# Fused attention and pooling block on eight cores: keys tiles loaded five tiles ahead, splits moved in two engine queues

**Trace summary.** The page is one execution under the profiler, slowest core; times in us unless marked ns, Lnnn a source line. Parts: engine busy times, 40 slices in busy tenths (PEclk is TensorE's granted clock), DMA queues, the critical chain, the costliest instruction groups (busy, mean ns, idle before and its releaser), DMA issues.

```text
span 328.8 us, 3867 instructions; the slowest of 8 cores (321.3 to 328.8 us)
## 1 busy us (share of the span) xinstructions
PE 300.6 (91%) x1500; PEld 185.6 (56%) x1500; DVE 143.3 (44%) x214; ACT 102.0 (31%) x160; POOL 18.3 (6%) x23
## 2 busy tenths in 40 slices
PE   2899999990966998999999999999989999999996
PEld 2678656440811654667577676433457777777331
DVE  2699615295025649711566310495313333331100
ACT  4798101515104511526533310503521111110200
POOL 3494000000000000000000000000000000000000
PEclk9998999886696997999999999988999999999999
DMA  6999999999043382936547557799999999999501
GB/s 154 312 260 276 321 269 355 320 328 336 30 137 121 129 293 90 297 91 251 183 159 286 158 176 257 200 310 329 335 334 341 335 295 305 350 333 351 209 9 55
DMA packets 23153, 79.59 MB, mean 242 GB/s; under 512 B 2704, under 2 KB 3344, under 8 KB 22544
## 3 DMA queue, kind: packets, MB, share of 16 engines
q1 hardware_dynamic: 23136, 79.36, 74.5%
HBM read 78.82 MB, written 0.52 MB: 241 GB/s over the span
## 4 chain that ended last, share of the span: by engine, by line
PE 73%; DMA 19%; DVE 3%; ACT 2%; SPq 1%; issue 0%; DVEq 0%
PE ps L352 73%; DMA raw<-in_w_tiles 12%; DMA e_raw<-in_w_tiles 7%; ACT w_hi L664 2%; DVE w_lo L917 1%; SPq L294 1%; SPq L301 1%; DVE small L1077 0%; DVE g L999 0%; DVE rot L998 0%; DVE kn L1055 0%; ACT sq L727 0%; DVE pool_gate L1116 0%; DVE attn_gate L1118 0%; ACT pool_gate L805 0%
## 5 line engine op out<-in xcount | busy, mean ns | idle before, releaser
L352 PE MATMUL ps<-xt_hi,w_hi 128*128 128x512 f32 x128 | 43.9, 426 | 6.2 <-ACT w_hi L670 4.8
L352 PE MATMUL ps<-raw,own_h 128*64 128x512 f32 x168 | 43.5, 651 | 0.0
L352 PE MATMUL ps<-xt_lo,w_hi 128*128 128x512 f32 x128 | 42.1, 412 | 0.6 <-DVE xt_lo L928 0.6
L352 PE MATMUL ps<-xt_hi,w_lo 128*128 128x512 f32 x128 | 42.0, 411 | 0.0
L917 DVE TENSOR_TENSOR w_lo<-raw,w_hi 128x1024 fp32r<-128x1024 f32 x15 | 18.3, 1223 | 39.4 <-ACT w_hi L664 39.3
L352 PEld LDWEIGHTS ps<-xt_hi,w_hi 128*128 128x128 f32 x128 | 25.1, 205 | 18.4 <-ACT w_hi L670 5.1
L1129 DVE TENSOR_SCALAR z_st<-ps,vecs 128x512 f32<-128x512 f32 x16 | 12.0, 750 | 45.0 <-PE ps L352 45.0
L664 ACT CAST w_hi<-raw 128x1024 fp32r<-128x1024 f32 x15 | 15.7, 1045 | 49.5 <-DMA raw<-in_w_tiles 49.5
L352 PEld LDWEIGHTS ps<-xt_lo,w_hi 128*128 128x128 f32 x128 | 25.6, 201 | 7.0 <-DVE xt_lo L928 1.4
L352 PEld LDWEIGHTS ps<-xt_hi,w_lo 128*128 128x128 f32 x128 | 25.5, 200 | 6.3 <-DVE w_lo L917 0.8
L352 PE MATMUL ps<-at_hi,xs_hi 128*128 128x512 f32 x64 | 26.6, 416 | 0.0
(11 more groups left out here) (143 smaller groups left out, 353.1 us busy)
## 6 DMA issues: line engine op xcount, KB each, us to landing
raw<-in_w_tiles SPq DMA_DIRECT2D x95, 512.0 KB, 9.2
e_raw<-in_w_tiles SPq DMA_DIRECT2D x34, 512.0 KB, 19.3
xt_raw<-in_x_cols SPq DMA_DIRECT2D x16, 256.0 KB, 5.7
xs_raw<-in_x_slices SPq DMA_DIRECT2D x4, 1024.0 KB, 23.1
halo<-in_x_halo SPq DMA_DIRECT2D x1, 640.0 KB, 21.6
raw<-in_w_first SPq DMA_DIRECT2D x4, 128.0 KB, 5.3
consts<-in_consts SPq DMA_DIRECT2D x1, 512.0 KB, 14.5
x_own<-in_x_own SPq DMA_DIRECT2D x1, 512.0 KB, 22.2
```

The lines of the kernel that those rows point to most:

```text
L352: return nc.tensor.matmul(dst, lhs, rhs, start=start, stop=stop, skip_group_check=True)
```

**Timings so far.**

| | before |
|---|---|
| time, median of 3 runs | 332.66 us (330.74 to 361.02) |
| profiled execution: its time, span of its slowest core | 330.63 us, 328.8 us |
| spans of the cores | 321.3 to 328.8 us |
| TensorE busy (PE) | 300.6 us, 91% |
| VectorE, ScalarE busy | 143.3 us, 102.0 us |
| bytes read and written, mean rate | 79.59 MB, 242 GB/s |
| chain that ended last | PE 73%, DMA 19%, DVE 3%, ACT 2% |

**Computes.**

```python
# SEQ=512, D_MODEL=2048, heads=8 (two of 64 each), all float32
h = rms_norm(x, norm_w)
proj = h @ w_in                                  # 2048 x 6144
q, k, v, g_a, u_p, g_p = jnp.split(proj, 6, axis=-1)   # in effect: six parts of 1024
attn = diff_attention(q, k, v, ...)              # norm of q and k, rope, two softmaxes, p0 - lam * p1, times v, norm
pool = multiscale_pool(u_p, w_pool, pool_scale)  # centred means over 2, 4, 8, 16 rows, then a 256 x 256 matmul a group
mixed = concat([attn * silu(g_a), pool * silu(g_p)])
return x + mixed @ w_out
```

**Change tried.** The tiles keep their order of use, but the order of loading is now a list of its own, `LOADS`. From K4 on, a keys tile is loaded about five places ahead of its place of use (K5 is the eighth load and not the thirteenth; K8 the 26th and not the 31st; K2, K3 and K4 keep or nearly keep their places), and the other tiles stand at most one place later. Slots, the waits for slots and the counts of landings follow the order of loading. The halo rows are loaded behind tile K5, so they too are loaded earlier, with the three waits that stand ahead of them. On ScalarE `split_hi(6)` moves behind the logarithm and exponential of the first keys round, `split_hi(8)` behind the copy of the queries and their squares, and `split_hi(9)` behind the second round's exponential. On VectorE `split_lo` of tiles 6, 7 and 9 moves behind more of the norm and rotation work. The arithmetic is unchanged.

```diff
-X_AFTER = {}
+def load_order():
+    order = list(range(STEPS))
+    for T in range(1, K_TILES - 1):
+        order.remove(K_AT[T + 1])
+        order.insert(order.index(K_AT[T]) + 1 if T < ROUNDS else order.index(K_AT[T] + 1), K_AT[T + 1])
+    return order
+
+LOADS = load_order()
+LOAD_AT = {n: m for m, n in enumerate(LOADS)}
...
-SLOT = [slot_of(n) for n in range(STEPS)]
+SLOT = [slot_of(LOAD_AT[n]) for n in range(STEPS)]
...
-            return raw_in[SLOT[n]], 16 * len([m for m in range(1, n + 1) if SLOT[m] == SLOT[n]])
+            return raw_in[SLOT[n]], 16 * len([m for m in LOADS[1:LOAD_AT[n] + 1] if SLOT[m] == SLOT[n]])
...
             def load_tile(n):
-                before = [m for m in range(n) if SLOT[m] == SLOT[n]]
+                before = [m for m in LOADS[:LOAD_AT[n]] if SLOT[m] == SLOT[n]]
...
-                elif n >= E0:
+                elif LOAD_AT[n] >= E0:
...
+            load_tile(at(4))
             load_tile(at(3, 1))
-            load_tile(at(4))
...
-            for n in range(at(4, 1), STEPS):
+            for n in LOADS[LOAD_AT[at(3, 2)] + 1:]:
                 load_tile(n)
...
# ScalarE
             split_hi(5)
             lambdas()
             rstd(slice(0, NS), 1)
-            split_hi(6)
             k_log(0)
             k_exp()
+            split_hi(6)
+            k_high(0)
             split_hi(7)
-            k_high(0)
             square_halo()
-            split_hi(8)
             copy_own(Q_BANK, 0, AT["Q", KT - 1], 0)
             q_square()
-            split_hi(9)
+            split_hi(8)
             k_square(1)
             q_norm()
             rstd(slice(ST, ST + 1), 2)
+            q_high()
             k_log(1)
-            q_high()
             k_exp()
+            split_hi(9)
             split_hi(10)
...
# VectorE
-            split_lo(6)
             k_root(0)
+            split_lo(6)
             k_norm(0)
             k_partner()
             k_cos()
             k_sin()
-            split_lo(7)
             k_rotated()
             k_low(0)
             lam_sign()
+            split_lo(7)
             halo_mean()
             split_lo(8)
             k_copy(1)
             q_means()
-            split_lo(9)
             q_newton()
             q_scale()
+            q_rotate()
             scaled_band()
+            q_low()
             k_means(1)
-            q_rotate()
-            q_low()
+            split_lo(9)
             split_lo(10)
```

More of the change, by code:

```diff
@@ L1161, in _ @@
             tables()
+            k_root(0)
             split_lo(6)
-            k_root(0)
             k_norm(0)
```

**Effect.** The edit saved 6.3% of the run time.

| | before | after |
|---|---|---|
| time, median of 4 executions | 331.70 us (330.66 to 361.02) | 310.49 us (309.29 to 312.06) |
| ratio after to before, 95% interval | | 0.9373 [0.9303, 0.9443] |
| span of the slowest core in the profiled execution | 328.8 us | 307.5 us |
| TensorE busy; rest of the span | 300.6 us; 28.2 us | 289.3 us; 18.2 us |
| mean granted clock, by core | 0.943 to 0.957 | 0.989 to 0.994 |

A forecast was written before the change was run, and what follows sets the result against it. The prediction took TensorE to bound the kernel (busy 300.6 of 328.8 us). It summed 13.9 (stops) + 1.5 (smaller waits) + 4 (clock) - 3 (transfers, halo) = 16.4 us saved, from 332.66 to about 316 us, between 310 and 324.

The forecast's parts named there:

- two stops of TensorE behind splits in ScalarE's queue: TensorE's waits for the queries copy (7.5 us, behind K8's split) and second-round squares (6.4 us, behind K9's) should go: 13.9 us.
- smaller terms: Beside the stops: 1.5 us from smaller waits, 4 us of clock regained, 3 us taken off for transfers and halo waits.
- moved forward as a block: Everything behind the stops, including the last keys tile and the opening of the 16 further slots, moves forward together.
- The low clock behind them: TensorE runs slowly for some microseconds after each stop (granted clock 0.74 and 0.86 there); 4 us estimated back.
- The going of two small waits: Most of TensorE's smaller waits of 0.8 and 1.0 us should go, counted as 1.5 us.
- the 3 us taken off for the full transfers: Up to 82 us transfers fill the engines (share 0.99); earlier keys tiles and halo push queries tiles back: 3 us lost.
- The halo's earlier place: Part of the 3 us taken off: earlier halo delays queries tiles, and its three waits can stop the load queue.
- The danger that the prediction named: TensorE waits for queries tiles and K9's late split, so waits only move: about 330 us; chance within 2% 0.07.

**Why the prediction was right, and where its sum was off.**

The prediction was 316 us, between 310 and 324, with 16.4 us saved. Measured were 310.49 us, 0.5 us inside the low edge of the range, and 21.2 us saved. The mechanism, two stops of TensorE behind splits in ScalarE's queue, was right; its smaller terms missed, as told below.

**The main cause.** In the kernel before TensorE stood still for 7.5 us and then for 6.4 us (5.6 to 8.0 and 4.3 to 6.4 us by core). Neither stop was for its own data: it waited for small ScalarE work (the copy of the queries, the squares of the second keys round) that stood in an in-order queue behind splits whose tiles had not landed. ScalarE's split of K8 started at 80.31 us and that of K9 at 99.71 us; with the change they no longer hold anything up, both waits are gone, and TensorE also loses no clock behind them. With a stop of 7.86 us put back into the changed kernel the span rose by 9.3 us, which is the stop and 1.74 us of half clock.

**The second stop came in part from the first.** The prediction counted two stops side by side. In the trace of the kernel before, the chain runs from the end of the first stop at 81.89 us through TensorE's matmuls to 93.7 us, then through the load of K9 (5.95 us) and its split to the squares that TensorE waited for. TensorE freed no slot while it stood, SyncE waited 17.5 us for one, and the transfers moved nothing from 86 to 94 us (core 0). With the same order of loading and the stop gone, its longest wait in this stretch was 8.3 us. Late transfers alone make no stop, however: with only the splits of K8 and K9 moved, the first stop stayed, the transfers again moved nothing from 90 to 92 us, and there was no second stop, since the squares no longer stood behind the split of K9.

**Either half of the change removes both stops.** With the loads alone, in the old queues, TensorE waited at most 1.4 us for the copy, and the kernel took 308.25 us (ratio 0.932 [0.925, 0.940]), as fast as the full change (0.937 [0.930, 0.944]). With the queues alone that wait was at most 1.9 us and the kernel took 313.6 to 316.8 us (0.949 [0.942, 0.955]) when no core was below a mean clock of 0.978. The prediction named both halves and didn't say that one suffices. The loads are the better half. With the queues alone the slowest core still waited 1.8 us for a keys tile's split and 2.5 us for VectorE (`combine`), and lost clock behind both; that this makes the whole difference was not shown.

**The stop for the copy had two holders, and the prediction named one.** Until 78.2 us ScalarE was in the squares of the halo, which stood behind a chain that began with the split of K6; only from 78.2 to 81.3 us was it K8's split. With only the splits of K8 and K9 moved, the first stop was still 6.2 us and the kernel took 321.8 us. More had to move: the splits of K6 and K7, which the full change also put later, or the landing of the tiles. The prediction took all 7.5 us as K8's.

**The sum, term by term, from milestones of TensorE.** The same four points in both kernels, each on its slowest core: the turn of the queries, the sum for the queries, the sums of the second keys round, and the first score. Start and length in us; first before, core 0:

```profile
81.89 2.08 PE L352 MATMUL ps<-ident_r,stack 128*128 128x128 f32 x8 [7.48 <-ACT stack L699]
...
90.81 1.02 PE L352 MATMUL ps<-q_chain,consts 128*128 128x512 f32 x2
...
101.85 3.75 PE L352 MATMUL ps<-sq,consts 128*128 128x512 f32 x4 [6.45 <-ACT sq L727]
...
116.79 0.50 PE L352 MATMUL ps<-k_hi,q_hi 128*128 128x512 f32 x1
```

then after, core 5:

```profile
72.60 1.16 PE L364 MATMUL ps<-ident_r,stack 128*128 128x128 f32 x8
...
79.07 1.02 PE L364 MATMUL ps<-q_chain,consts 128*128 128x512 f32 x2
...
83.61 1.98 PE L364 MATMUL ps<-sq,consts 128*128 128x512 f32 x4
...
95.80 0.50 PE L364 MATMUL ps<-k_hi,q_hi 128*128 128x512 f32 x1
```

The lead of the changed kernel is 9.29, 11.74, 18.24 and 20.99 us at these points, and 21.3 us at the end: all of it is made by 96 us, and the rest moved forward as a block, as predicted. Its steps:

- The two stops, summed to 13.9 us, went: the second as sized (the lead grew by 6.50 us across it), the first with 1.8 us more ahead of it, of which below.
- The low clock behind them was sized at 4 us. Measured are 2.45 us between the first two points and 2.75 us between the last two, together 5.2 us. Eight small matmuls take 2.08 us in place of 1.16, four sums 3.75 in place of 1.98: about half the clock, 1.2 GHz.
- The going of two small waits, 0.8 us for a split and 1.0 us for VectorE (`combine`), was sized at 1.5 us. The first went, but it stood on core 0 alone; the second is still 0.9 us (with the loads alone, in the old queues, the waits of no core list it). Waits for the keys' low part took 3.0 us on the slowest core in place of 0.6. No gain of this term is seen.
- **The term that was most wrong is the 3 us taken off for the full transfers.** The queries tiles did land late, with waits of 0.53 and 1.08 us near 50 us, 1.6 us in all. The halo's earlier place was no part of it: SyncE did stand 4.9 us for the work ahead of the halo, but with the halo loaded late again (0.4 us) the kernel took 311.3 us, with waits of 1.76 us in the same place. And no net loss is left: at the turn of the queries the lead was 9.29 us, 1.8 us more than the first stop.
- These 1.8 us add up from four parts. The changed kernel lost 1.6 us by the waits for queries tiles and 0.9 us by a later start of the stream (17.68 against 16.78 us), and saved the wait of 0.8 us. The rest, about 3.5 us, is clock: the kernel before ran TensorE at 0.83 from 20 to 35 us and from 60 to 75 us (0.82 to 0.91 and 0.81 to 0.84 on its eight cores), and the changed kernel at 1.00 on this core. Pairs of matmuls started 0.525 us apart in place of 0.455; over the 13.3 us and 12.3 us in which that lasted (21.5 to 34.8 and 62.1 to 74.4 us, granted clock 0.81) this gives an estimate of 25.6 x (1 - 0.455/0.525) = 3.4 us. No term of the prediction stands for it.

These 3.4 us can't be credited to the change. From 20 to 35 us TensorE did almost the same work in both kernels, and neither had stopped since the start. Seven other executions of the kernel before, with cores at mean clocks of 0.949 to 0.979, took 331.8 to 334.0 us, so its time doesn't seem to need them; whether that clock made the kernel before longer, or only its first stop shorter, is not shown. Stops and the clock behind them make 19.1 of the 21.2 us; the last 2 us stay unassigned, and what makes that level come and go stayed open. In all the saving was 4.8 us above the sum: 1.2 us more for the low clock behind the stops, 3.3 us at the turn of the queries (1.8 us gained where 3 us were taken off and 1.5 us counted), and 0.3 us behind the first score. So the sum was near for the stops alone, and the 310.49 us lie at the edge of the range by things that it did not hold.

The danger that the prediction named, a late split of K9 behind a long chain of norms, did not come about: ScalarE began it at 96.02 us, and TensorE took up K9 at 98.39 us without a wait.

**What to carry to other kernels.**

When the busiest engine waits for a small instruction of another engine, look at what that engine did just before it: if it idled for a transfer that the small instruction doesn't need, the cause is the order of an in-order queue. Then follow the blocked work back further than one step, since a second holder may end nearly as late; moving only the nearest one here (with the split of K9) bought 3.1% and not 6%. Look forward too: a stop of the engine that frees the buffers also stops the transfers, and so can make the next stop. Where a load can be issued a few places earlier, try that first: it did alone what the reordered queues did not do fully.

**What the runs showed of the hardware.**

A stop of TensorE costs more than itself. Behind stops of 6.4 to 7.9 us the next matmuls ran at about half rate, for 1.7 to 2.8 us of added time each. Shorter waits can cost it too: in the changed kernel, behind a wait of 2.03 us for the keys' low part that ended at 203.99 us, the granted clock was 0.51 from 204 to 206 us; with the queues alone it was 0.50 within a few microseconds behind waits of 1.8 and 2.5 us. Behind a wait of 1.4 us, that for the copy with the loads alone, the turn took its usual 1.16 us. The Trainium skill, "TensorE: Matmul & The Clock Gate", section "The HAM clock gate (the "warmup" mystery)", says that the throttled clock is the default and that activity releases it. The traces agree: in the kernel before the granted clock was 0.50, the lower level of 1.2 GHz, from 82 to 86 us behind the first stop, and 1.00 from 88 to 94 us, with TensorE busy throughout.

There is also a level between the two. In the kernel with the new queues alone four cores showed a granted clock of 0.81 from 77 to 230 us with no wait of over 1.8 us ahead of it since the start of the kernel, and spanned 324 us where the others spanned 304 to 311 us. Low mean clocks fell on neighbouring cores in pairs (0 and 1, 2 and 3, 4 and 5, 6 and 7) and on other pairs from one execution of the same kernel to the next. The same page of the Trainium skill, section "Seeing it yourself", describes a peak-current limiter that takes a whole die to 13/16 (81.2%) of the clock once three of its cores run dense matmuls. The level agrees. Its reach doesn't: here two cores of a die were at 0.81 while the other two stayed at 0.98 or more, and the changed kernel kept all eight busy with matmuls at a mean clock of 0.983 or more.
